# A decoder trunk on one core: the attention sweep's turns stand one chunk of scores later, its distance table is made in slices, its stores wait a tile later, and the expert stage's GpSimd program is written out

## The chip, the cores and the metric

The kernel runs on one core of one Trainium2 chip. The metric is the device time of one execution in microseconds (us), the median of the runs shown. One more execution was taken by the hardware profiler; all rows below come from it. The engines are named as the profile names them: PE (TensorE; PEld is its weight load), DVE (VectorE), ACT (ScalarE), POOL (GpSimd) and SP (SyncE, which issues most transfers).

## The reference, cut to what matters

One layer of a decoder trunk on 2048 tokens of width 1024. The change touches two of its stages.

```python
# causal differential attention with a distance bias, 4 heads, 2 score maps each
s = einsum('bhmqd,bhmkd->bhmqk', qb, k) * scale
s = s - slopes[None, :, None, None, None] * dist        # dist = query - key, -inf above the diagonal
p = softmax(s, axis=-1)
attn = p[:, :, 0] - lam * p[:, :, 1]
o = einsum('bhqk,bhkd->bhqd', attn, v)                   # then rmsnorm of o, stored
# mixture of experts: tokens sorted by expert into blocks of 128 rows
n_blocks = (a_ + MOE_BLOCK - 1) // MOE_BLOCK + N_EXPERTS
hid = silu(xb @ w_g[e]) * (xb @ w_u[e]);  y = hid @ w_d[e]
y_out = segment_sum(ys[dest] * gate, tok)                # added to the residual rows
```

## The kernel before, in words

The kernel is a chain of stages, each a block in which all engines have a program of their own and meet by semaphores: front, mid, `diff_phase` (the sweep), out, cross, route, `expert_phase`, combine. Each engine runs its program strictly in order, so an instruction that waits holds everything behind it.

**The sweep** handles N = 64 query tiles: 4 heads of NT = 16 tiles of 128 queries. Tile n has number i = n % 16 in its head; its scores cover (i + 1) * 128 keys in chunks of up to 512, so tiles 0 to 3 have one chunk, 4 to 7 two, 8 to 11 three and 12 to 15 four; 160 chunks in all. In this text "narrow" tiles have one or two chunks and "wide" ones three or four, and "step n" is all that the programs do while the scores of tile n are made. For chunk (n, k):

- PE makes the scores of both maps (`score`, L1346, three accumulating pairs of matmuls into `sps`, two chunks deep).
- DVE adds the distance bias from `tab` and keeps the running minimum (`bias`, L1281, one instruction for each map), writing `pr[n % 3]`. Before the first bias of tile n it waits until all turns of tile n - 3 are done, since they read the same `pr` (L1324).
- ACT takes the exponentials of the whole tile in two instructions (`exps`, L1183), a step later.
- DVE makes the mixing weight (`weights`, L1288, which waits for the result of tile n - 3 because of `r` and `l`), then joins the two maps chunk by chunk (`join`, L1295), two steps later: the joins of tile n - 2 stand between the biases of tile n.
- PE transposes the joined chunk (`turn`, L1374, into one of two `tps` banks), ACT copies it out (`copy`, L1189), and PE multiplies it with the values (`weigh`, L1382). `weigh` stands one or two turns behind.
- ACT scales and squares the finished row block (`result`, L1196), POOL normalises it (`finish`, L1159), SP stores it (`store`, L1119).

Between the chunks PE also does 84 **parts** of another computation (`of_memory`, L1394): M and Q are transposes, K is the key/value projection of the memory, F and V fold it into two weight matrices. They use the same two `tps` banks; ACT copies them out (`part_out`), for F and V DVE makes the low half (`part_low`), SP loads their weights (`after_part`) and stores F and V. The next head's queries, keys and values are loaded on SP's queue by `head`.

The order of it all is written by hand in one generator and, for each engine, in a loop of its own:

```python
for n in range(N + 2):
    s = chunks(n % NT) if n < N else 0
    t = chunks((n - 2) % NT) if n >= 2 else 0
    for x in range(max(s, t)):
        if x < s: yield "S", n, n % NT, x
        if x < t: yield "T", n - 2, (n - 2) % NT, x
```

On PE a "T" is kept until the next "S" and turned right behind that score. So the turn of (n - 2, k) stands behind score (n, k + 1).

**The table** `tab[0]` is made by POOL at the sweep's start over all 2048 columns (L1152 to L1156); DVE's first bias waits for it. Two later heads use it scaled by 0.0625 (L1179).

**The expert stage** runs NBLK = 47 blocks of 128 rows; the last of them hold no rows and PE leaves out their large matmuls. For each block POOL fetches the rows by an indirect DMA (`gather`), copies the gate column (`gates`), and adds the finished block to the residual in memory by a second indirect DMA (`scatter`), each of which waits until the one before has landed. POOL's body is a hardware loop over pairs of blocks, and each DMA's index column is first copied to a small tile of its own (L2185, L2204).

Of the kernel before, what the change touches and what calls it, by code (L numbers as in the profile page):

```python
# [30 lines left out]
P = 128  # L31
# [907 lines left out]
def diff_phase(nc, c, hi_d, lo_d, vd_d, gain, lambdas, mixed, mem, w_cq, w_ckv, w_co, wqk_d, wvo_d):  # L939
# [4 lines left out]
    BACK = SEQ - P  # L944

# [44 lines left out]
    def bank_uses():  # L990

        late = []
        for what, n, i, k in steps():
            if what == "S":
                yield from late
                late = []
                for part in parts_at(first(n) + k):
                    yield part
            else:
                late.append((n, k))  # L1000
                if n >= N - 2:
                    yield from late
                    late = []

    uses = list(bank_uses())
# [3 lines left out]
    with ExitStack() as ctx:  # L1009
# [40 lines left out]
        with nc.Block() as block:  # L1050
            @block.sync
            def _(sp):
# [84 lines left out]
                for n in range(N + 3):  # L1137
# [12 lines left out]
            def _(pool):  # L1150
                o = Order(pool, pool_step)
                o(pool.iota(tab[1][:], [[1, SEQ]], base=-BACK, channel_multiplier=-1, allow_small_or_imprecise_dtypes=True))  # L1152
                o(pool.affine_select(out=tab[1][:], in_=tab[1][:], compare_op=ALU.is_ge, fill=NEG, base=BACK,
                                     pattern=[[-1, SEQ]], channel_multiplier=1))
                o(pool.tensor_scalar(tab[0][:], tab[1][:], 0.25 * DQK ** 0.5, None, ALU.mult))
                pool.sem_inc(tab_ok, 1)  # L1156
# [25 lines left out]
            def _(act):  # L1182
# [6 lines left out]
                def copy(n, i, k):  # L1189
# [4 lines left out]
                    act.activation(aT[:, g % 4, 0:b, :], tps[:, bank[n, k], 0:b, :], ACT.Copy).then_inc(a_out, 1)  # L1194
# [46 lines left out]
                for n in range(N + 2):  # L1241
                    turns = [(n - 2, (n - 2) % NT, k) for k in range(chunks((n - 2) % NT))] if n >= 2 else []
# [9 lines left out]
                    for x in range(4):  # L1252
                        if n < N and x < chunks(n % NT):
                            for part in parts_at(first(n) + x):
                                part_out(part)
                        if x < len(turns):
                            copy(*turns[x])
                        if x == 1 and 1 <= n <= N:
# [6 lines left out]
            def _(dve):  # L1265
# [50 lines left out]
                for what, n, i, k in steps():  # L1316
                    if what == "S":
# [3 lines left out]
                        if i == k == 0:  # L1321
                            dve.wait_ge(tab_ok, n // NT + 1)
# [22 lines left out]
            def _(pe):  # L1345
# [16 lines left out]
                def bank_free(use):  # L1362
# [8 lines left out]
                    else:  # L1371
                        pe.wait_ge(a_out, first(last[0]) + last[1] + 1)

                def turn(n, i, k):  # L1374
                    g = first(n) + k
                    pe.wait_ge(joined, g + 1)
                    bank_free((n, k))
                    for b in range(width(i, k) // P):
                        last = pe.transpose(tps[:, bank[n, k], b, :], pr[n % 3][0][:, k * W + b * P:k * W + (b + 1) * P], c.ident[:])  # L1379
# [46 lines left out]
                ready, behind = [], []  # L1426

                def turn_ready():
                    while ready:
                        turn(*ready[0])  # L1430
                        behind.append(ready.pop(0))
                        if len(behind) > (2 if chunks(behind[-1][1]) > 1 else 1):
                            weigh(*behind.pop(0))

                for what, n, i, k in steps():
                    if what == "S":
                        score(n, i, k)
                        turn_ready()
                        for part in parts_at(first(n) + k):
                            of_memory(part)  # L1440
                    else:
                        ready.append((n, i, k))
                        if n >= N - 2:
                            turn_ready()
                for where in behind:
                    weigh(*where)
# [641 lines left out]
def expert_phase(nc, c, h4, w_gate, w_up, w_down, rows, outs, weight, table, x3, raw, first_in):  # L2088
# [13 lines left out]
    with ExitStack() as ctx:  # L2102
# [3 lines left out]
        idx = [sb(f"idx{u}", [P, 1], I32) for u in range(2)]  # L2106
# [4 lines left out]
        oidx = [sb(f"oidx{u}", [P, 1], I32) for u in range(2)]  # L2111
# [6 lines left out]
        gu_dma, dn_dma, gu_raw, dn_raw, idx_ok, pool_go, y_out, passed, gate_ok = (sem(n) for n in (  # L2118
            "gu_dma", "dn_dma", "gu_raw", "dn_raw", "idx_ok", "pool_go", "y_out", "passed", "gate_ok"))
        out_idx_ok, y_free = sem("out_idx_ok"), sem("y_free")  # L2120
# [19 lines left out]
        with nc.Block() as block:  # L2140
# [39 lines left out]
            def _(pool):  # L2180
                def gather(b, u):
# [382 lines left out]
```

## Time and profile before

| what | value |
|---|---|
| median of 3 runs | 2884.12 us (2881.39 to 2891.96) |
| the profiled execution | 2884.46 us, its span 2882.4 us |
| granted TensorE clock, mean | 0.937 of full speed |
| busy share of the span | PE 87%, PEld 73%, DVE 42%, ACT 34%, POOL 15% |
| sweep, first to last matmul | 722.9 to 1309.6 us |
| expert stage, first transpose to the combine stage | 2042.0 to 2832.7 us |

The span runs from the first to the last instruction of the profiled execution; 2.1 us of its time lie around it. A wait in square brackets in a row is the idle time of that engine right before the instruction, with what ended it.

### The profile page before, as it was taken

How to read it: one execution, taken by the hardware profiler on the slowest of the kernel's cores; microseconds unless marked ns; L12 is line 12 of the kernel's file. 1: busy time of each engine (PE TensorE's matmuls, PEld its weight loads, DVE VectorE, ACT ScalarE, POOL GpSimd, SP SyncE). 2: the span in 40 equal slices, each digit the busy share in tenths (PEclk: the TensorE clock that was granted, in tenths of full speed). 3: DMA queues.
4: the chain of work that ended last, by engine and by line, in shares of the span. 5: the costliest groups of instructions: out<-in, count | busy, mean ns of one | idle time of the engine just before them, and what ended most of it. 6: DMA issues, size and time to landing. Idle time of an engine off the chain costs nothing. (4 is left out here: it accounts for less than half of the span.)

```text
span 2882.4 us, 40495 instructions
## 1 busy us (share of the span) xinstructions
PE 2516.5 (87%) x14176; PEld 2099.5 (73%) x14176; DVE 1212.8 (42%) x2171; ACT 973.8 (34%) x1801; POOL 429.3 (15%) x714
## 2 busy tenths in 40 slices
PE   7999789998697988887995999995799999999950
PEld 6888688887586766556884888884688888888840
DVE  4222233333554657563211333334455554545432
ACT  4222221121553556553001222221244443434332
POOL 1000011111313132211000000000121222122232
PEclk9999899999798989998997999997799999999975
DMA  6333334443513142235534221223365776566357
GB/s 203 145 125 117 141 140 149 164 161 100 198 50 112 57 139 67 100 106 194 209 118 162 88 87 58 87 81 124 123 203 170 233 233 203 176 198 225 101 112 259
DMA packets 202276, 412.06 MB, mean 143 GB/s; under 512 B 18448, under 2 KB 96560, under 8 KB 200240
## 3 DMA queue, kind: packets, MB, share of 16 engines
q1 hardware_dynamic: 186320, 352.83, 35.1%
q0 software_dynamic: 13536, 49.29, 7.1%
q10 hardware_dynamic: 2304, 8.39, 0.7%
q8 instruction: 74, 1.21, 0.2%
q14 instruction: 42, 0.34, 0.0%
HBM read 276.77 MB, written 133.69 MB: 142 GB/s over the span
## 5 line engine op out<-in xcount | busy, mean ns | idle before, releaser
L2348 PE MATMUL exp_gups<-exp_wh,exp_xT 128*128 128x512 f32 x624 | 250.8, 402 | 4.8 <-DVE exp_wl L2300 3.5
L2349 PE MATMUL exp_gups<-exp_wl,exp_xT 128*128 128x512 f32 x624 | 247.2, 396 | 0.0
L2350 PE MATMUL exp_gups<-exp_wh,exp_xT 128*128 128x512 f32 x624 | 247.1, 396 | 0.0
L2300 DVE TENSOR_TENSOR exp_wl<-raw,exp_wh 128x1024 fp32r<-128x1024 f32 x192 | 220.9, 1220 | 20.4 <-ACT exp_wh L2253 19.3
L844 PE MATMUL mid_job<-hts,mid_w 128*128 128x256 f32 x1536 | 192.0, 283 | 18.0 <-POOLq L645 10.0
L844 PEld LDWEIGHTS mid_job<-hts,mid_w 128*128 128x128 f32 x1536 | 185.3, 190 | 21.0 <-DVE mid_w L737 10.5
L1593 PE MATMUL cross_sc<-wqk,cross_hT 128*128 128x512 f32 x768 | 185.3, 401 | 2.0 <-DVE cross_hT L1762 2.0
L445 PE MATMUL front_job<-front_w,hts 128*128 128x512 f32 x768 | 184.8, 398 | 1.8 <-DVE hts L355 1.4
L2253 ACT ACTIVATE exp_wh<-raw 128x1024 fp32r<-128x1024 f32 x192 | 185.5, 1053 | 1.4 <-issue 0.4
L1593 PE MATMUL cross_acc<-cross_wvo,cross_pT 128*128 128x512 f32 x768 | 179.5, 393 | 0.0
L1593 PEld LDWEIGHTS cross_sc<-wqk,cross_hT 128*128 128x128 f32 x768 | 145.8, 192 | 35.5 <-DVE cross_hT L1762 2.4
L445 PEld LDWEIGHTS front_job<-front_w,hts 128*128 128x128 f32 x768 | 143.8, 190 | 35.4 <-DVE hts L355 1.8
L1593 PE MATMUL out_acc<-out_w,out_oT 128*128 128x512 f32 x720 | 166.9, 391 | 0.0
L1593 PEld LDWEIGHTS cross_acc<-cross_wvo,cross_pT 128*128 128x128 f32 x768 | 143.8, 189 | 29.4
L1186 ACT ACTIVATE diff_pr<-diff_pr,diff_nmx 128x128 f32<-128x128 f32 (+15 forms) x128 | 152.5, 1191 | 8.5 <-DVE diff_nmx L1283 8.5
L1391 PE MATMUL diff_ops<-diff_v,diff_aT 128*128 128x128 f32 x1088 | 154.4, 284 | 0.0
L1593 PEld LDWEIGHTS out_acc<-out_w,out_oT 128*128 128x128 f32 x720 | 134.1, 188 | 27.2
L1283 DVE CUSTOM_DVE_ANT_0 diff_pr<-diff_sps,diff_tab,diff_nmx 128x512 f32<-128x512 f32 (+2 forms) x192 | 117.1, 647 | 73.3 <-PE diff_sps L1358 73.1
L1379 PE MATMUL diff_tps<-all_ident,diff_pr 128*128 128x128 f32 x544 | 96.7, 295 | 54.0 <-DVE diff_pr L1297 53.2
L1391 PEld LDWEIGHTS diff_ops<-diff_v,diff_aT 128*128 128x128 f32 x1088 | 141.8, 201 | 0.0
L2348 PEld LDWEIGHTS exp_gups<-exp_wh,exp_xT 128*128 128x128 f32 x624 | 117.7, 189 | 32.5 <-DVE exp_wl L2300 3.9
L2350 PEld LDWEIGHTS exp_gups<-exp_wh,exp_xT 128*128 128x128 f32 x624 | 117.6, 188 | 28.8
(309 smaller groups left out, 4392.7 us busy)
## 6 DMA issues: line engine op xcount, KB each, us to landing
raw<-in_w_e_gate SPq DMA_DIRECT2D x16, 2048.0 KB, 13.3
raw<-in_w_e_up SPq DMA_DIRECT2D x16, 2048.0 KB, 18.1
raw<-in_w_e_down SPq DMA_DIRECT2D x16, 2048.0 KB, 9.0
hl<-hts SPq DMA_DIRECT2D x8, 2048.0 KB, 10.4
hts<-hl SPq DMA_DIRECT2D x7, 2048.0 KB, 10.6
front_xin<-in_x SPq DMA_DIRECT2D x16, 512.0 KB, 5.5
hi_d<-mid_qk_hi SPq DMA_DIRECT2D x32, 256.0 KB, 3.6
lo_d<-mid_qk_lo SPq DMA_DIRECT2D x32, 256.0 KB, 4.0
```

Source lines behind the costliest of these rows:

```text
L445: last = pe.matmul(job[:, j % 4, :], hts[t // 2 % 2][:, a, k, (t % 2) * P:(t % 2 + 1) * P], w[:, b, k, col:col + 512], start=(k == 0 and a ...
L844: last = pe.matmul(job[:, (6 * n + h + h // 2) % 3, m * GT:(m + 1) * GT], w[:, a, k, cols], buffer(n)[:, b, k, :], start=(k == 0 and a == ...
L1186: act.activation(pr[w][m][:, 0:(i + 1) * P], pr[w][m][:, 0:(i + 1) * P], ACT.Exp, scale=-1.0, bias=nmx[w][:, m, chunks(i) - 1:chunks(i)], ...
L1283: dve.tensor_tensor_reduce(pr[w][m][:, cols], sps[:, 2 * ((first(n) + k) % 2) + m, 0:width(i, k)], tab[n // NT % 2][:, at:at + width(i, k) ...
L1379: last = pe.transpose(tps[:, bank[n, k], b, :], pr[n % 3][0][:, k * W + b * P:k * W + (b + 1) * P], c.ident[:])
L1391: last = pe.matmul(ops[:, n % 2, 0:DV], aT[:, g % 4, b, :], v[n // NT % 2][:, t, :], start=(t == 0), stop=(t == i))
L1593: last = pe.matmul(dst, left[:, a, k, :], right[:, b, k, cols], start=(n == 0), stop=(n == len(passes) - 1))
L2253: act.activation(wh[:, cols], raw[:, cols], ACT.Copy).then_inc(s[name], 1)
L2300: dve.tensor_tensor(wl[:, cols], raw[:, cols], wh[:, cols].bitcast(F32), ALU.subtract).then_inc(s[name], 1)
L2348: pe.matmul(dst, left[:, 0, k, :], wh[:, cols], start=first, stop=False)
L2349: pe.matmul(dst, left[:, 0, k, :], wl[:, cols], start=False, stop=False)
L2350: return pe.matmul(dst, left[:, 1, k, :], wh[:, cols], start=False, stop=last)
```

## The change

Three edits in the sweep and one in the expert stage.

1. **Turns.** One generator, `matrix_order`, now says in which order PE scores, turns, weighs and does parts, and in which step each falls. A "T" waits until one further "S" has passed, so that the turn of (n - 2, k) stands behind score (n, k + 2). Turns of tile n - 3 that are still open at the first score of tile n are done there at once, since DVE's bias of tile n needs them. ACT's copies and parts follow the same order, its second `exps` of a step stands ahead of the fourth item (or the last), and `result` stands at the end of the step in which PE's last `weigh` of that tile falls.
2. **Table.** POOL makes it in four slices of 512 columns, the diagonal's slice first; DVE waits for one slice more at tiles 0, 4, 8 and 12 of the first head.
3. **Stores.** SP's `store` and the load of the next head stand a tile later against the parts' loads and stores; the head load itself follows store 16 or 32, not 17 or 33.
4. **Experts.** POOL's program is unrolled for all 47 blocks; the two index copies and their semaphores are gone, the DMAs take their indices from the table's column.

```diff
-            if what == "S":
-                yield from late
+                now = n
+                yield now, "S", (n, i, k)
+                while waiting and waiting[0][0] <= n - 3:
+                    ready.append(waiting.pop(0))
+                yield from turns(now)
+                ready.extend(waiting)
+                waiting.clear()
                 for part in parts_at(first(n) + k):
-                    yield part
+                    yield now, "U", part
             else:
-                late.append((n, k))
+                waiting.append((n, i, k))
...
-                    if n >= 3:
-                        store(n - 3)
-                        if (n - 3) % NT == 1 and NT <= n - 3 < (HEADS - 1) * NT:
-                            head((n - 3) // NT + 1)
+                    if n >= 4:
+                        store(n - 4)
+                        if n % NT == 4 and NT < n < (HEADS - 1) * NT:
+                            head(n // NT + 1)
...
+                for x in range(SLICES):
+                    at = SEQ - (x + 1) * SLICE
+                    here = slice(at, at + SLICE)
+                    o(pool.iota(tab[1][:, here], [[1, SLICE]], base=at - BACK, channel_multiplier=-1, allow_small_or_imprecise_dtypes=True))
+                    if x == 0:
+                        o(pool.affine_select(out=tab[1][:, here], in_=tab[1][:, here], compare_op=ALU.is_ge, fill=NEG, base=BACK - at,
+                                             pattern=[[-1, SLICE]], channel_multiplier=1))
+                    pool.tensor_scalar(tab[0][:, here], tab[1][:, here], 0.25 * DQK ** 0.5, None, ALU.mult).then_inc(tab_ok, 1)
...
-                    if n >= 3:
-                        result(n - 3)
+                    for now, what, where in order:
+                        if now == n and what == "W" and where[2] == chunks(where[1]) - 1 and where[0] < N - 1:
+                            result(where[0])
...
-                    pool.tensor_copy(idx[u][:], rows[:, bass.ds(b, 1)]).then_inc(idx_ok, 1)
-                    pool.wait_ge(idx_ok, b + 1)
-                    pool.sem_inc(pool_go, 1)
-                    pool.indirect_dma_start(out=xg[u][:], out_offset=None, in_=h4[:, :],
-                                            in_offset=bass.IndirectOffsetOnAxis(ap=idx[u][:, 0:1], axis=0)
-                                            ).then_inc(x_in[u], 16)
+                    pool.indirect_dma_start(out=xg[b % 2][:], out_offset=None, in_=h4[:, :],
+                                            in_offset=bass.IndirectOffsetOnAxis(ap=rows[:, b:b + 1], axis=0)
+                                            ).then_inc(x_in[b % 2], 16)
...
-                    pool.tensor_copy(oidx[u][:], outs[:, bass.ds(b, 1)]).then_inc(out_idx_ok, 1)
-                    pool.wait_ge(out_idx_ok, b + 1)
```

**Place 1: PE, step 28** (second head, its first four-chunk tile). `diff_sps` are scores, `diff_tps` from `all_ident` turns (pr1 is tile 25, pr2 tile 26), `diff_ops` weighs, `diff_tps` from `diff_wch` a K part. Before, from behind the tile's first score:

```order
L1379 MATMUL diff_tps<-all_ident,diff_pr10 128x128 x2
L1391 MATMUL diff_ops<-diff_v1,diff_aT 128x128 x4
L1358 MATMUL diff_sps<-diff_qk_hi1 128x512 x2
L1358 MATMUL diff_sps<-diff_qk_lo1,diff_qk_hi1 128x512 x2
L1358 MATMUL diff_sps<-diff_qk_hi1,diff_qk_lo1 128x512 x2
L1379 MATMUL diff_tps<-all_ident,diff_pr20 128x128 x4
L1391 MATMUL diff_ops<-diff_v1,diff_aT 128x128 x4
L1408 MATMUL diff_tps<-diff_memT_or_wqT,diff_wch0 128x128 x8
```

Now, from the same point to the first turn of tile 26:

```order
L1410 MATMUL diff_tps<-all_ident,diff_pr10 128x128 x4
L1422 MATMUL diff_ops<-diff_v1,diff_aT 128x128
L1410 MATMUL diff_tps<-all_ident,diff_pr10 128x128 x2
L1422 MATMUL diff_ops<-diff_v1,diff_aT 128x128 x4
L1389 MATMUL diff_sps<-diff_qk_hi1 128x512 x2
L1389 MATMUL diff_sps<-diff_qk_lo1,diff_qk_hi1 128x512 x2
L1389 MATMUL diff_sps<-diff_qk_hi1,diff_qk_lo1 128x512 x2
L1439 MATMUL diff_tps<-diff_memT_or_wqT,diff_wch0 128x128 x8
L1389 MATMUL diff_sps<-diff_qk_hi1 128x512 x2
L1389 MATMUL diff_sps<-diff_qk_lo1,diff_qk_hi1 128x512 x2
L1389 MATMUL diff_sps<-diff_qk_hi1,diff_qk_lo1 128x512 x2
L1410 MATMUL diff_tps<-all_ident,diff_pr20 128x128 x4
```

The turn of (26, 0) moved from behind the second score of tile 28 to behind the third, and two turns with their weighs now stand behind the tile's first score.

**Place 2: ACT, steps 19 and 20** (second head, one- and two-chunk tiles). `diff_pr` are the exponentials of tile n - 1 (pr0 tile 18, pr1 tile 19), `diff_aT` the copies, `diff_kvT` a K part, `diff_o_sb` and `diff_sq` the result (o_sb1 tile 16, o_sb2 tile 17, o_sb0 tile 15). Before:

```order
L1186 ACTIVATE diff_pr00,diff_l0<-diff_pr00,diff_nmx0 128x384
L1225 ACTIVATE diff_kvT<-diff_tps 128x128
L1194 ACTIVATE diff_aT<-diff_tps 128x256
L1186 ACTIVATE diff_pr01,diff_l0<-diff_pr01,diff_nmx0 128x384
L1201 ACTIVATE diff_o_sb1<-diff_ops,diff_r1 128x128
L1203 ACTIVATE diff_sq1,diff_ss1<-diff_o_sb1 128x128
L1186 ACTIVATE diff_pr10,diff_l1<-diff_pr10,diff_nmx1 128x512
```

Now:

```order
L1213 ACTIVATE diff_pr00,diff_l0<-diff_pr00,diff_nmx0 128x384
L1221 ACTIVATE diff_aT<-diff_tps 128x128
L1213 ACTIVATE diff_pr01,diff_l0<-diff_pr01,diff_nmx0 128x384
L1252 ACTIVATE diff_kvT<-diff_tps 128x128
L1213 ACTIVATE diff_pr10,diff_l1<-diff_pr10,diff_nmx1 128x512
L1221 ACTIVATE diff_aT<-diff_tps 128x256
L1213 ACTIVATE diff_pr11,diff_l1<-diff_pr11,diff_nmx1 128x512
L1252 ACTIVATE diff_kvT<-diff_tps 128x128
L1228 ACTIVATE diff_o_sb0<-diff_ops,diff_r0 128x128
```

The result of tile 16, which stood between the exponentials of tiles 18 and 19, stands behind those of tile 20 now, and that of tile 15 behind those of tile 19.

**Place 3: POOL, one block of the expert stage.** Now, the written-out row of three that repeats:

```order
L2202 DMA exp_xg0<-h4,rows 128x1024
L2211 COPY exp_gcol0<-weight 128x1
L2221 DMA x3<-exp_y1,outs 2176x1024
L2202 DMA exp_xg1<-h4,rows 128x1024
L2211 COPY exp_gcol1<-weight 128x1
```

Before, the tail of its program behind the loop, with a copy ahead of each DMA:

```order
L2197 COPY exp_gcol1<-weight 128x1
L2204 COPY exp_oidx0<-outs 128x1
L2209 DMA x3<-exp_y0,exp_oidx0 2176x1024
L2197 COPY exp_gcol0<-weight 128x1
L2204 COPY exp_oidx1<-outs 128x1
L2209 DMA x3<-exp_y1,exp_oidx1 2176x1024
```

The index copies between the landing of one scatter and the issue of the next are gone; the order of gather, gate and scatter is the same.

## Rows read from the trace of the kernel before

**Rows 1.** Windows of the sweep: from:to, length, PE busy (instructions), granted clock, DMA share, GB/s

```profile
869.00:926.70 57.70, 39.73 (x259) 0.85 0.41 127
...
1023.00:1071.40 48.40, 36.58 (x191) 0.75 0.51 162
...
1165.00:1210.40 45.40, 32.50 (x179) 0.92 0.27 92
...
722.88:1309.60 586.72, 491.01 (x3376) 0.92 0.31 101
```

**Rows 2.** Waits of the whole sweep: who <- whom: us in total, times, longest

```profile
PE diff_tps L1379 <- DVE diff_pr L1297: 53.2, 50, 3.4
...
DVE diff_pr L1283 <- PE diff_tps L1379: 78.2, 30, 12.9
...
ACT diff_o_sb L1201 <- PE diff_ops L1391: 51.6, 15, 6.1
```

**Rows 3.** The same PE wait by stretch: 738 to 778, 869, 1023, 1165, 1292

```profile
PE diff_tps L1379 <- DVE diff_pr L1297: 8.1, 5, 2.1
...
PE diff_tps L1379 <- DVE diff_pr L1297: 5.5, 3, 3.0
...
PE diff_tps L1379 <- DVE diff_pr L1297: 3.3, 4, 1.7
...
PE diff_tps L1379 <- DVE diff_pr L1297: 5.0, 4, 1.7
...
PE diff_tps L1379 <- DVE diff_pr L1297: 1.6, 3, 0.9
```

**Rows 4.** Timeline of PE and DVE in step 28: start, us, engine line op, idle before

```profile
958.92 0.51 PE L1358 MATMUL diff_sps<-diff_qk_hi 64*128 64x512 f32 x2
...
960.62 0.66 PE L1379 MATMUL diff_tps<-all_ident,diff_pr 128*128 128x128 f32 x4 [0.74 <-DVE diff_pr L1297]
...
962.00 1.95 PE L1408 MATMUL diff_tps<-diff_memT_or_wqT,diff_wch 128*128 128x128 f32 x16
...
958.13 0.69 DVE L1283 CUSTOM_DVE_ANT_0 diff_pr<-diff_sps,diff_tab 128x512 f32<-128x512 f32 x1 [2.02 <-PE diff_tps L1379]
...
959.81 0.75 DVE L1297 SCALAR_TENSOR_TENSOR diff_pr<-diff_pr,diff_mixw 128x512 f32<-128x512 f32 x1
```

**Rows 5.** Timeline of a head's start, steps 20 to 23, of five engines

```profile
878.37 5.37 POOL L1179 TENSOR_SCALAR diff_tab<-diff_tab 128x2048 f32<-128x2048 f32 x1
...
878.33 4.08 DVE L1297 SCALAR_TENSOR_TENSOR diff_pr<-diff_pr,diff_mixw 128x384 f32<-128x384 f32 x1
...
883.84 0.37 ACT L1201 ACTIVATE diff_o_sb<-diff_ops,diff_r 128x128 f32<-128x128 f32 x1 [6.09 <-PE diff_ops L1391]
...
894.24 0.52 SPq L1057 DMA_DIRECT2D diff_qk_hi<-hi_d  x1
...
915.26 0.98 PE L1408 MATMUL diff_tps<-diff_memT_or_wqT,diff_wch 128*128 128x128 f32 x3 [7.63 <-issue]
```

**Rows 6.** Timeline of the sweep's start, DVE and PE

```profile
726.02 0.29 DVE L1283 CUSTOM_DVE_ANT_0 diff_pr<-diff_sps,diff_tab 128x128 f32<-128x128 f32 x1 [15.56 <-POOLq L1156]
...
732.63 0.47 PE L1379 MATMUL diff_tps<-all_ident,diff_pr 128*128 128x128 f32 x1 [3.44 <-DVE diff_pr L1297]
...
738.43 0.80 PE L1358 MATMUL diff_sps<-diff_qk_hi 64*128 64x512 f32 x2 [5.33 <-DMA diff_qk_lo<-lo_d]
```

**Rows 7.** Expert stage: a window (busy PE, PEld, DVE, ACT, POOL; clock, DMA), then timeline

```profile
2040.00:2752.00 712.00, 704.71 (x3253) 572.39 (x3254) 349.21 (x386) 294.81 (x387) 137.44 (x193) 0.99 0.60 190
...
2761.49 0.75 DVE L2309 TENSOR_SCALAR exp_y<-exp_yps,exp_gcol 128x512 f32<-128x512 f32 x1 [4.54 <-PE exp_yps L2350]
...
2763.11 1.61 POOL L2209 DMA_INDIRECT x<-exp_y,exp_oidx  x1 [1.50 <-DVE exp_y L2309]
...
2820.18 0.18 POOL L2204 COPY exp_oidx<-outs 128x1 int32<-128x1 int32 x1 [4.59 <-DMA x<-exp_y,exp_oidx]
2821.19 1.57 POOL L2209 DMA_INDIRECT x<-exp_y,exp_oidx  x1 [0.82 <-POOL exp_oidx L2204]
```

More of the change, by code:

```diff
@@ L988, in stored_part, with matrix_order, turns @@
         return folded.index(part)
-    def bank_uses():
-        late = []
+    def matrix_order():
+        waiting, ready, behind = [], [], []
+        def turns(now):
+            while ready:
+                where = ready.pop(0)
+                yield now, "T", where
+                behind.append(where)
+                if len(behind) > (2 if chunks(where[1]) > 1 else 1):
+                    yield now, "W", behind.pop(0)
+        now = 0
         for what, n, i, k in steps():
             if what == "S":
-                yield from late
-                late = []
+                now = n
[5 more added lines that the diff above has]
+                waiting.clear()
                 for part in parts_at(first(n) + k):
-                    yield part
+                    yield now, "U", part
             else:
-                late.append((n, k))
+                waiting.append((n, i, k))
                 if n >= N - 2:
-                    yield from late
-                    late = []
-    uses = list(bank_uses())
+                    now = n + 2
+                    ready.extend(waiting)
+                    waiting.clear()
+                    yield from turns(now)
+        for where in behind:
+            yield now, "W", where
+    order = list(matrix_order())
+    uses = [where for now, what, where in order if what in "TU"]
     bank = {use: n % 2 for n, use in enumerate(uses)}
@@ L1251, in _ @@
                         exps(n - 1, (n - 1) % NT, 0)
[L1252 to L1258, printed above, removed]
-                            exps(n - 1, (n - 1) % NT, 1)
-                    if n >= 3:
-                        result(n - 3)
+                    turned_now = [(what, where) for now, what, where in order if now == n and what in "TU"]
+                    for x, (what, where) in enumerate(turned_now):
+                        if x == min(3, len(turned_now) - 1) and 1 <= n <= N:
+                            exps(n - 1, (n - 1) % NT, 1)
+                        if what == "T":
+                            copy(*where)
+                        else:
+                            part_out(where)
+                    if not turned_now and 1 <= n <= N:
+                        exps(n - 1, (n - 1) % NT, 1)
+                    for now, what, where in order:
+                        if now == n and what == "W" and where[2] == chunks(where[1]) - 1 and where[0] < N - 1:
+                            result(where[0])
                 result(N - 1)
@@ L1424, in of_memory @@
                     last.then_inc(fold_mm, 1)
[L1426 to L1435, printed above, removed]
-                    if what == "S":
[L1437 to L1440, printed above, removed]
-                    else:
[L1442 to L1446, printed above, removed]
+                for now, what, where in order:
+                    if what == "S":
+                        score(*where)
+                    elif what == "T":
+                        turn(*where)
+                    elif what == "W":
+                        weigh(*where)
+                    else:
+                        of_memory(where)
 def out_phase(nc, c, x, mixed, w_out, x2, wqk, wqk_d):
```

75 lines of the change are left out of this document (31 added, 44 removed).

## The prediction

> **What bounds the kernel now.** I read the page first, then each stage that the change touches in windows, then the waits of PE there, and the timeline last. The sweep runs from 722.9 to 1309.6 us. PE is busy 491 of its 586.7 us at a mean granted clock of 0.92 [rows 1]; no other engine comes near that. So the sweep is PE's, and what counts is where PE stands still, 96 us in all. The largest part has one name: the turn waits for the join, 50 times, 53.2 us [rows 2]. By stretch [rows 3] 8.1 of it fall between 738 and 778, then 5.5, 3.3 and 5.0 into the starts of heads two, three and four, and 1.6 behind the last scores; 3.4 is the very first turn [rows 6]. The remaining 26.3 us are the wide tiles.
>
> Why a wide tile waits is in step 28 [rows 4]. DVE may not bias tile 28 before tile 25 is turned: the bias starts at 958.13 with PE as releaser. Behind two biases and the weight the join of (26, 0) starts at 959.81 and takes 0.75, so it ends at 960.56. PE has nothing to do meanwhile but the next score, from 958.92 to 959.88 (0.9 us), and then stands 0.74 until 960.62. Turn and weigh behind it take until the K part at 962.00, 0.5 and 0.9, the part 1.9.
>
> The starts of the later heads are the other place. Three windows of 57.7, 48.4 and 45.4 us hold 18.0, 11.8 and 12.9 us of idle PE and the clock falls to 0.85, 0.75 and 0.92 [rows 1]. There ACT, in order, holds the exponentials of the next tile behind the result of an older one, whose last weigh PE has behind a turn that needs younger exponentials: ACT sat 6.09 us before one such result [rows 5], 51.6 us in 15 places in the sweep [rows 2]. In the second head a transfer is added: the load issued at 894.24 is by its shapes 5 MB long, and the K weights behind it let PE go on only at 915.26, after 7.63 us [rows 5].
>
> In the expert stage PE is busy 704.7 of 712 us between 2040 and 2752 [rows 7]; POOL there is free. Then come eight blocks without rows, and the chain is scatter to scatter: the one at 2763.11 waits for DVE's y, and from it to the last at 2821.19 are 8 steps of 7.26 us [rows 7].
>
> **The change part by part.**
>
> *Turns in wide tiles.* The joins keep their place on DVE, the turn gets one more score, and often a part, ahead of it. I replay step 28 in the new order. PE turns the last chunk of tile 25 as soon as DVE has joined it; DVE's first bias starts then and the join of (26, 0) ends 960.56 - 958.13 = 2.43 later. PE does meanwhile one weigh (0.9), one score (0.9), here the K part (1.9) and another score (0.9): 4.6 us with a part, 2.7 without. Both are above 2.43, so the wait goes. The third score needs the first bias pair, 1.3 us (1.68 from its start to the join's, less 0.4 for the weight), against weigh and score, 1.8: covered by 0.5. What is added: behind a tile's first score two turns with a weigh between stand, so the first bias starts some 1.4 us later (0.5 turn, 0.9 weigh). In a wide tile DVE's cycle is four times (1.3 + 0.75) plus 0.4, plus 0.5 for the turn that it waits for, 9.1; PE's without any part is four times (0.9 + 0.5 + 0.9), 9.2. With parts PE has 1 to 4 us more. So DVE can take the delay, but in tiles without parts barely. If nothing remains I gain 26.3; if each added 1.4 us in the 23 tiles that now have such a pair comes through where nothing was covered, I lose 32. The second would need DVE without slack everywhere, and it waits for PE 78.2 us on turns alone [rows 2], so I take four fifths of the first: **21 us**, with 5 to 26 as bounds.
>
> *Results and starts of the later heads.* ACT no longer sits before a result ahead of the exponentials. But DVE's weight of tile n - 2 needs the result of tile n - 5, and that now stands at the end of a step, behind a part that PE makes after its last score: copy of the part (0.75, taken as a join's), result 0.37, weight 0.4, join 0.75 and the gaps give some 2.3 us from the part's end, against one score of 0.9 on PE, so about 1.5 us of wait stay at four or so tiles of each head. Third head: 11.8 falls to about 6.4, gain 5.4. Fourth: 12.9 to 5.9, gain 7. Second: the load stands behind store 16 instead of 17; the work of steps 19 to 21 up to its K part, without the waits on results, ends by my replay at 881.9, the result of 16 at 882.6, but POOL, which scales the table (5.37) from about 880, normalises it only then, some 2 us. That puts the issue at 887.7 instead of 894.24, 6.5 earlier, and landing with it, as the 21 us between issue and 915.26 are transfer. But behind that stall PE now has one turn and weigh more to do (1.2), and the results of tiles 15 to 18 behind the K part cost 1.8. Gain 3.5. Together **16 us**. Bounds: nothing, if ACT only meets the same wait later, and 42.7, if all idle time of the three windows goes.
>
> *That scaling* shows in the rows as a clash: DVE's join of 384 columns at 878.33 took 4.08 us, while POOL scaled the table from 878.37 for 5.37; a join of 512 columns takes 0.75 [rows 4, 5]. The Trainium skill says in SBUF — State Buffer, "Who interferes with whom", that a DVE instruction with two SBUF inputs contends with a GpSimd instruction that reads SBUF, and that the loser blocks fully. By that rule the clash is moved, not removed: the scaling comes some 2 us later and meets the join of the next tile, 3.3 us as before. By the row alone the join gets away. As the load in the second head decides when PE goes on, the sum is the same by both.
>
> *Table in slices.* DVE's first bias waited until 726.02 for the table, 15.56 us; PE's first matmul is at 722.9. A quarter of the table needs about a quarter of POOL's time and is ready before the scores, so the first bias starts some 2.4 us earlier. The cover: PE then stands at its fifth tile until 738.43 for a transfer, 5.33 us, with all before it done [rows 6]. **0**; if the cover were gone, 2.4.
>
> *Turns between 738 and 778.* 8.1 us of waits in five narrow or three-chunk tiles [rows 3]. There DVE's cycle (4.5 us and a turn) is as long as PE's; I take **3**, of 0 to 8.
>
> *Stores a tile later.* SP's queue lets the parts' loads and stores pass sooner by a tile; a store costs nothing itself, since POOL needs `fin` back two tiles later. Its worth is in the 16 above.
>
> *Expert stage.* In each of the eight steps the index copy goes. It starts at 2820.18 and the scatter at 2821.19, 1.01 apart; where y was late, the scatter started 0.87 after y's end (2761.49 + 0.75 to 2763.11) [rows 7]. So the issue's own lead remains and only some 0.15 to 0.2 is saved, 8 times 0.2, and 0.3 at the first gather: **2 us**. Bounds: 0, and 8 times 1.01 = 8.1, if the lead can run before the landing.
>
> Sum: 21 + 16 + 0 + 3 + 2 = 42. The profiled execution took 2884.46, the median of the runs is 2884.12, so it stands for them. 2884.5 - 42 = **2842.5 us**, 1.5% faster. A difference under 0.5% (14.4 us) I count as none, about what a measurement of this kernel can tell.
>
> **The rivals.**
>
> *DVE becomes the bound.* For it: the pairs of turns delay each tile's first bias, and 9.1 against 9.2 is no slack. Against: the parts. If the 16 four-chunk tiles each keep their wait and pay half a pair, the first term is 5 and the head starts give 5: gain 15, 2870.
>
> *The results turn against it (slower).* DVE's weight waits for a result placed later. It is one wait in each of the 16 two-chunk tiles; priced like ACT's longest, 6.09 [rows 5], it costs 97 us against 42, net 55 slower, 2940. It decides from 2.6 us for each such tile above the 1.5 that I counted. Against it: the chain above comes to 2.3, hardly to 8.
>
> *The clock stays up.* In the three head starts PE was busy 39.7, 36.6 and 32.5 us at 0.85, 0.75 and 0.92 [rows 1]: 6.0 + 9.1 + 2.6 = 18 us are the clock's. If the shorter stalls keep it at 2.4 GHz, the gain is 60, 2824. The Trainium skill holds, in TensorE: Matmul & The Clock Gate, "Part 1: The HAM clock gate", that the clock follows how busy PE has been; by that rule some of this comes. I leave it out of the sum, since the second head's stall stays long.
>
> *The change does nothing:* the turn waits only move to weighs or scores, 2882. The replay of step 28 speaks against it.
>
> **How the numbers follow.** Forecast (gain 25 to 55) 0.60, clock and more (over 55) 0.13, DVE bound (gain about 15, 0.09 of it over the bound) 0.14, nothing 0.07, slower 0.06. Faster: 0.60 + 0.13 + 0.09 = 0.82; same 0.12; slower 0.06. The range leaves out the tails beyond 74 us of gain and below 14: 2810 to 2870. The likeliest case alone spans 2829 to 2860.
>
> **What would show it.** Right: the wait of the turn for the join falls from 53 to under 25 us in the sweep; ACT's wait before its results falls well below 51.6; the sweep's end comes at about 1270; the second load of a head starts some 6 us earlier against its head; the scatters stand 7.0 to 7.1 apart; 738.43 does not move. Wrong: waits of PE's scores for the bias, of the turns for joins in narrow tiles above 3 us each, a longer stall for the K weights, or a POOL program that waits for its code in the last blocks.

## The result, and the profile after

| | median (us) | lowest to highest | against before |
|---|---|---|---|
| before | 2883.99 (4 runs) | 2881.39 to 2891.96 | |
| changed | 2804.89 (4 runs) | 2803.78 to 2808.96 | 0.9724 (0.9708 to 0.9739) |

The kernel is 79 us faster; I forecast 42 and a range that ended at 74. The direction was right, the size was not. The profiled execution took 2808.96 us, span 2806.9, 75.5 less than the span before. It splits by the first matmuls of the stages: sweep 61.0, expert stage to the combine stage 16.0, sweep's start 0.6, combine 0.5; the out stage gave back 1.8 and cross and route 0.9.

**The sweep by stretch.** I cut it where a tile's first score starts: tiles 0 to 11, 12 to 19, 20 to 24, 25 to 35, 36 to 41, 42 to 51, 52 to 57, 58 to the end. So the third, fifth and seventh row hold the starts of heads two, three and four; the others but the first hold wide tiles. Windows of the kernel before (from:to, length, busy time of PE, PEld, DVE, ACT, POOL, granted clock, DMA share, GB/s):

```profile
722.88:799.20 76.32, 56.54 (x384) 44.56 (x385) 43.70 (x141) 43.44 (x112) 26.56 (x37) 0.78 0.56 186
799.20:873.06 73.86, 69.28 (x555) 60.03 (x555) 41.75 (x120) 39.63 (x86) 15.29 (x28) 0.98 0.15 43
873.06:928.12 55.06, 37.16 (x241) 30.78 (x241) 22.60 (x62) 18.93 (x56) 17.45 (x25) 0.85 0.42 132
928.12:1027.27 99.15, 91.69 (x706) 76.57 (x706) 60.96 (x174) 57.90 (x122) 20.95 (x40) 0.98 0.20 61
1027.27:1082.62 55.35, 42.72 (x233) 32.03 (x232) 29.80 (x87) 27.79 (x73) 19.12 (x29) 0.78 0.50 161
1082.62:1167.06 84.44, 75.84 (x555) 60.27 (x554) 58.00 (x164) 57.20 (x117) 19.85 (x36) 1.00 0.19 64
1167.06:1221.45 54.39, 40.79 (x225) 25.89 (x224) 31.22 (x95) 26.59 (x69) 14.35 (x28) 0.94 0.31 106
1221.45:1309.60 88.15, 76.99 (x489) 53.90 (x488) 54.71 (x143) 51.27 (x96) 18.31 (x35) 0.98 0.28 96
```

The same tiles in the changed kernel, and its whole sweep, the last row of [rows 1]:

```profile
722.26:787.94 65.68, 52.70 (x378) 41.19 (x379) 43.34 (x141) 41.55 (x108) 22.59 (x35) 0.83 0.64 214
787.94:856.90 68.96, 68.19 (x561) 59.18 (x560) 41.87 (x120) 41.55 (x92) 15.05 (x32) 1.00 0.17 47
856.90:905.65 48.75, 31.38 (x233) 25.96 (x233) 20.80 (x62) 18.06 (x51) 15.48 (x21) 0.86 0.48 149
905.65:997.30 91.65, 90.45 (x713) 75.91 (x712) 60.68 (x174) 58.06 (x128) 20.56 (x44) 1.00 0.22 66
997.30:1037.83 40.53, 33.55 (x222) 24.83 (x221) 29.23 (x86) 23.84 (x61) 17.34 (x25) 0.96 0.64 206
1037.83:1118.27 80.44, 76.78 (x565) 61.49 (x564) 57.66 (x164) 59.36 (x123) 18.04 (x38) 1.00 0.23 73
1118.27:1168.61 50.34, 40.34 (x215) 25.75 (x214) 31.14 (x95) 26.19 (x67) 13.83 (x27) 0.93 0.33 111
1168.61:1248.10 79.49, 76.24 (x499) 54.06 (x498) 55.17 (x143) 50.86 (x98) 19.36 (x39) 1.00 0.32 110
...
722.26:1248.10 525.84, 469.63 (x3376) 368.38 (x3376) 339.90 (x983) 319.46 (x724) 142.25 (x260) 0.96 0.35 112
```

Read length less PE busy: the idle time of the whole sweep falls from 95.7 to 56.2 us, by 39.5; my terms for the sweep came to 40. But PE's busy time falls too, from 491.0 to 469.6, for the same 3376 matmuls: 21.4 us that no term held. Nearly all of them are the clock. The stretches of the sweep granted 1.2 GHz add up to 91.0 us before (12 of them) and 46.4 after (5), and PE was busy for 68.0 and 28.0 us of them. If that work takes half as long at 2.4 GHz, the 40 us fewer are some 20 saved, an estimate; the other 1.4 stay open.

Waits of the changed sweep, who <- whom: us in total, times, longest ([rows 2] has those of before):

```profile
DVE diff_pr L1312 <- PE diff_tps L1410: 86.6, 49, 5.4
...
DVE diff_r L1320 <- ACT diff_o_sb L1228: 47.5, 12, 17.7
...
PE diff_tps L1410 <- DVE diff_pr L1326: 24.6, 24, 5.0
...
ACT diff_o_sb L1228 <- PE diff_ops L1422: 2.5, 5, 1.4
```

The turn waits 24.6 us for the join instead of 53.2, and ACT's wait before a result went from 51.6 to 2.5. In its place DVE's weight now waits for the result, 47.5 us in 12 places: the wait my slower rival named, but at head starts alone. The longest, 17.7 at 897.0, is PE's wait for the K weights passed on; the other 11 are 2.7 on average.

The second head's start, each engine from its own timeline ([rows 5]), and the start of the sweep ([rows 6]):

```profile
864.37 5.37 POOL L1206 TENSOR_SCALAR diff_tab<-diff_tab 128x2048 f32<-128x2048 f32 x1
...
866.02 1.99 DVE L1321 SCALAR_TENSOR_TENSOR diff_mixw<-diff_l,diff_neglam,diff_r 128x1 f32<-128x1 f32 x1
868.05 0.75 DVE L1326 SCALAR_TENSOR_TENSOR diff_pr<-diff_pr,diff_mixw 128x512 f32<-128x512 f32 x1
...
875.05 0.17 DVE L1320 RECIPROCAL diff_r<-diff_l 128x2 f32<-128x2 f32 x1 [4.20 <-ACT diff_o_sb L1228]
...
872.29 0.52 SPq L1080 DMA_DIRECT2D diff_qk_hi<-hi_d  x1
...
892.63 3.75 PE L1439 MATMUL diff_tps<-diff_memT_or_wqT,diff_wch 128*128 128x128 f32 x16 [12.85 <-issue]
...
723.33 0.29 DVE L1312 CUSTOM_DVE_ANT_0 diff_pr<-diff_sps,diff_tab 128x128 f32<-128x128 f32 x1 [13.78 <-PE diff_sps L1389]
...
731.46 0.47 PE L1410 MATMUL diff_tps<-all_ident,diff_pr 128*128 128x128 f32 x1 [4.96 <-DVE diff_pr L1326]
737.13 0.80 PE L1389 MATMUL diff_sps<-diff_qk_hi 64*128 64x512 f32 x2 [5.19 <-DMA diff_qk_lo<-lo_d]
```

**The expert stage.** PE is at work without a break and at full clock in both kernels, so a window of 600 us counts how fast it goes. First the kernel before, then the changed one:

```profile
2100.00:2700.00 600.00, 600.00 (x2785) 487.79 (x2784) 304.83 (x337) 256.24 (x337) 119.98 (x165) 1.00 0.64 204
```

```profile
2041.00:2641.00 600.00, 600.00 (x2852) 499.96 (x2850) 311.32 (x344) 259.82 (x342) 103.77 (x102) 1.00 0.65 206
```

The same instructions, 2.4% more of them in the same time. Starts of neighbouring gate and up matmuls lie 233.3 ns apart before and 227.2 after (mean of 1782 and 1781 distances, those over 250 ns left out). The tail, the steps behind the last block with rows, was my whole term, and it is not shorter. Its scatters on POOL:

```profile
2687.25 1.60 POOL L2221 DMA_INDIRECT x<-exp_y,outs  x1 [5.23 <-DVE exp_y L2310]
...
2746.05 1.54 POOL L2221 DMA_INDIRECT x<-exp_y,outs  x1 [5.43 <-DMA x<-exp_y,outs]
```

Eight steps take 58.80 us, 7.35 each, against 58.08 and 7.26 [rows 7]. One of the eight is an odd one of 8.64. Over the profiled executions of all kernels here, the ten with the new POOL program have 6.97 to 7.35 a step, 7.09 on average, and the four with the old one 7.03 to 7.26, 7.12 on average: the program makes no difference that shows.

### The profile page after: what moved, and what is told of

Read it like the earlier page. It is cut to its first block and busy times, and to the rows that moved or that the text cites. A ratio compares the mean times of both kernels' runs of the same rounds, so it can differ in the third digit from the quotient of the medians.

```text
span 2806.9 us, 40017 instructions
## 1 busy us (share of the span) xinstructions
PE 2480.0 (88%) x14176; PEld 2086.0 (74%) x14176; DVE 1209.5 (43%) x2171; ACT 970.6 (35%) x1801; POOL 395.2 (14%) x626
## 5 line engine op out<-in xcount | busy, mean ns | idle before, releaser
L2349 PE MATMUL exp_gups<-exp_wh,exp_xT 128*128 128x512 f32 x624 | 247.8, 397 | 4.7 <-DVE exp_wl L2301 3.5
L2351 PE MATMUL exp_gups<-exp_wh,exp_xT 128*128 128x512 f32 x624 | 244.2, 391 | 0.0
L844 PEld LDWEIGHTS mid_job<-hts,mid_w 128*128 128x128 f32 x1536 | 185.6, 190 | 20.6 <-POOLq L645 10.2
L2221 POOL DMA_INDIRECT x<-exp_y,outs x47 | 75.2, 1599 | 592.8 <-DVE exp_y L2310 537.5
L1422 PEld LDWEIGHTS diff_ops<-diff_v,diff_aT 128*128 128x128 f32 x1088 | 135.8, 194 | 0.1
L2350 PEld LDWEIGHTS exp_gups<-exp_wl,exp_xT 128*128 128x128 f32 x624 | 118.0, 189 | 23.4
```

The costliest lines, as they stand in the source:

```text
L844: last = pe.matmul(job[:, (6 * n + h + h // 2) % 3, m * GT:(m + 1) * GT], w[:, a, k, cols], buffer(n)[:, b, k, :], start=(k == 0 and a == ...
L1422: last = pe.matmul(ops[:, n % 2, 0:DV], aT[:, g % 4, b, :], v[n // NT % 2][:, t, :], start=(t == 0), stop=(t == i))
L2221: pool.indirect_dma_start(out=x3[:, :], out_offset=bass.IndirectOffsetOnAxis(ap=outs[:, b:b + 1], axis=0), in_=y[b % 2][:], in_offset=None ...
L2349: pe.matmul(dst, left[:, 0, k, :], wh[:, cols], start=first, stop=False)
L2350: pe.matmul(dst, left[:, 0, k, :], wl[:, cols], start=False, stop=False)
L2351: return pe.matmul(dst, left[:, 1, k, :], wh[:, cols], start=False, stop=last)
```

## The experiments

Two things stood unexplained: what quickens PE in the expert stage, and how much of the sweep is order, stores, table and clock.

### 1 and 2. The place of two tiles

In the built program four one-column index tiles are gone, which took 32 bytes each of every partition. Two of them stood ahead of xT and hT, the weights of the large matmuls, so these lie 64 bytes lower. `place_only` makes that move and nothing else; `pad_back` takes it back in the changed kernel.

```diff
-        idx = [sb(f"idx{u}", [P, 1], I32) for u in range(2)]
         xT = sb("xT", [P, 2, KC, P], F32R)
...
         gcol = [sb(f"gcol{u}", [P, 1]) for u in range(2)]
+        idx = [sb(f"idx{u}", [P, 1], I32) for u in range(2)]
```

> The kernel before, with nothing changed but the place of four one-column tiles of the expert stage: the index columns stand behind all other tiles, so that xT and hT lie 64 bytes lower in each partition, as they do in the changed kernel. In the two profiles the large matmuls of the expert stage follow each other every 233.3 ns before and every 227.2 ns after, some 2,800 of them. Theory P (placement: the weights of a matmul and its moving rows now lie at the same offset modulo 512 bytes): cadence 227 ns, 16 to 17 us faster than before, about 2867. Rival Q (the written-out POOL program and the missing copies make PE's operands come faster): cadence stays 233 and the time stays at 2884.

```diff
+        unused = sb("unused", [P, 16])
         xT = sb("xT", [P, 2, KC, P], F32R)
```

> The changed kernel with 64 unused bytes in each partition ahead of xT, so that xT and hT lie where they lay in the kernel before; POOL's program stays written out. Theory P: cadence back to 233 ns, 16 us slower than the changed kernel, about 2821. Rival Q: 2805, cadence 227.

Measured: 2867.13 us (0.9943 of before, 0.9926 to 0.9959) and 2820.68 (0.9782, 0.9765 to 0.9798). That is 16.6 faster than before and 15.8 slower than the changed kernel. The windows of `place_only` and of `pad_back`:

```profile
2104.00:2704.00 600.00, 600.00 (x2851) 499.94 (x2850) 311.36 (x344) 259.80 (x342) 123.00 (x170) 1.00 0.65 206
```

```profile
2041.00:2641.00 600.00, 600.00 (x2783) 487.69 (x2782) 304.70 (x337) 256.22 (x337) 101.14 (x99) 1.00 0.64 204
```

2851 matmuls with the old POOL program (170 instructions there), 2783 with the new one (99). The place does it all, and the POOL program nothing.

### 3 and 4. Order and stores

Both take parts of the change over into the kernel before: `order_stores` edits 1 and 3, `stores_only` edit 3 alone.

> The kernel before with the new order of turns, weighs, copies and results, and with the stores a tile later; the table is made whole and the expert stage is the old one. Theory (the order does it): the sweep becomes about 61 us shorter, of which some 39 are idle time of PE and some 22 stretches at half the clock that no longer come; the time is about 2825. Rival (the table in slices or the expert stage does a good part of the sweep's gain, for instance the 7.7 us at the start): above 2833. A third (the transfer at the fifth tile covers the table, as I forecast): within 1 us of what the changed kernel with a whole table would give.

> The kernel before with the stores and the load of the next head a tile later, and nothing else. I gave this edit nothing by itself. Theory: 2884, within 3 us; the load of the second head starts about where it did, as it follows store 16 instead of 17. Rival: the parts' weights come sooner, and up to 10 us of PE's waits go; or POOL, which needs its output tile back, waits for the later stores, and it is a few us slower.

Measured: `order_stores` 2822.3 (0.9791, 0.9774 to 0.9807), its sweep 523.9 us in the profile, 50.9 of them at half clock. It is 61.5 faster than before, and with the 16.6 of the placement that makes 2805.7, against 2804.89: slices and the new POOL program together are worth 0.8 us, which is no measurable difference. `stores_only` 2874.4 (0.9976, 0.9965 to 0.9987), 9 us below the 2883.77 of before in medians and 7 by the ratio, whose interval means 4 to 10. Most of the gain in its profile lies in one place, tiles 20 to 24, whose window is followed here by the first issue of the next head's load and by the K part behind it:

```profile
872.57:917.76 45.19, 34.93 (x240) 28.77 (x240) 22.60 (x62) 18.93 (x56) 17.38 (x25) 0.89 0.51 160
...
886.72 0.53 SPq L1057 DMA_DIRECT2D diff_qk_hi<-hi_d  x1
...
907.00 2.02 PE L1408 MATMUL diff_tps<-diff_memT_or_wqT,diff_wch 128*128 128x128 f32 x16
```

45.2 us where before had 55.1. The load of the next head keeps its place among the parts' loads, in step 20 of either kernel, and the K weights stand behind it in both; only the store ahead of it is that of tile 16 instead of 17. So it is issued at 886.72 instead of 894.24, 7.0 us earlier against tile 20's first score, the K weights behind it land at 906.9 instead of 915.2, and the wait of 7.63 is gone. The rival of that run was right, and the edit isn't free of effect, as I had thought. The new order without the late stores wasn't tried. By my reading of the programs, which no run shows, SP would wait to store a tile whose last weigh PE has behind a part, and the store that frees that part's buffer stands behind it on SP.

### 5 and 6. Other offsets

`aligned` puts unused bytes ahead of tiles in front, mid and cross; two probes shift more pairs.

```diff
+        pad_f = sb("pad_f", [P, 16])
         w = sb("w", [P, 2, KC, W1], F32R)
...
+        pad_m = sb("pad_m", [P, 16])
         w = sb("w", [P, 2, KC, W2], F32R)
...
-        hT3, pT = (sb(n, [P, 2, KC, P], F32R) for n in ("hT3", "pT"))
+        pad_h = sb("pad_h", [P, 96])
+        hT3 = sb("hT3", [P, 2, KC, P], F32R)
+        pad_p = sb("pad_p", [P, 32])
+        pT = sb("pT", [P, 2, KC, P], F32R)
```

> The changed kernel with unused bytes ahead of the weights of front (64) and mid (64) and ahead of hT3 (384) and pT (128) in cross: now the two operands of every large matmul of mid and cross lie at the same offset modulo 512 in a partition; in front they do for a quarter of the weight's rows (its row is 12416 bytes, 128 over a multiple of 512). Theory (same offset, fast cadence): the scores' matmuls of cross follow each other every 227 ns where it was 232 (768 of them, 4 us), those of mid every 113 instead of 118 (1536, 7.7 us) and 227 instead of 233 (384, 2.3 us), front gains 1: about 15 us faster than the changed kernel, 2790. Rival (the place matters in the expert stage alone, or other engines bound mid): 2800 to 2805.

> The changed kernel with other unused bytes: the offset of a matmul's weights against its moving rows, modulo 512, becomes 256 for gate and up (it was 0), 384 for down (0), 32 for out (0), 192 for the scores of cross (128), 256 for the second product of cross (0). Theory in its narrow form (only offset 0 is fast): all five at 231 to 234 ns. In a wider form (a multiple of 256 is enough): gate and up and the second product of cross stay at 227. Rival (the absolute address counts): some pattern that the difference doesn't explain.

> As the first probe, with the differences 448 for gate and up, 32 for down, 128 for out, 384 for the scores of cross, 288 for the second product of cross. Narrow form: all at 231 to 234 ns. If the penalty grows with the distance, 448 and 32 are nearest to 227.

Measured: `aligned` 2800.44 (0.9711, 0.9695 to 0.9727), 4.4 below the changed kernel and 10 short of the expectation. The 768 scores' matmuls of cross came from 232.3 to 227.0 ns, 4.1 us in all, as expected. The rest missed: the 1536 matmuls of mid with 256 columns, for which the expectation had 113 ns, came to 120 instead of 118, the 384 with 512 columns from 233.4 to 228.7 and not to 227, and front's stayed at 232. Mid as a whole was no shorter. The time lies where the rival had it, but not for its first reason: the place matters outside the expert stage too. The probes: 2808.93 and 2817.95, one run each. Mean distance between starts of 512-column matmuls, by the offset of the weights against the moving rows modulo 512, from the profiles of before, of the changed kernel and of these three:

```
offset   ns (where)
   0     227.0 (out), 227.3 (cross 2nd), 227.2 (gate/up, down), 227.0 (scores of cross, aligned)
  32     233.3 (out), 232.8 (down)
  64     233.3 (gate/up, down, before)
 128     232.3 (scores of cross), 232.3 (out)
 192     229.0 (scores of cross)
 256     227.6 (gate/up), 227.3 (cross 2nd)
 288     233.4 (cross 2nd)
 384     232.4 (down), 232.3 (scores of cross)
 448     228.8 (gate/up)
```

The wider form holds: 0 and 256 are alike, 192 and 448 too, and what counts is the difference modulo 256. It is each pair's own: in the first probe gate and up (256) stayed fast while down (384) became slow. Mid's matmuls of 512 columns fit at 64 (233.4), 320 (233.3) and 448 (228.9); at 0 they are the one exception, 228.7. Why it is so, and why a difference of 32 costs 6 ns and one of 192 only 2, no run here tells.

The Trainium skill says in TensorE: Matmul & The Clock Gate, "Step-by-step: what each phase is for", that streaming rows and weights come through two independent read ports, so that loading the next weights takes no read bandwidth from the running matmul. That gives no reason for a tile's place to matter. Here it does, and the measurement decides: 2785 and 2851 matmuls in 600 us with nothing but the place of tiles changed.

### 7. Turns in narrow steps alone

```diff
-                while waiting and waiting[0][0] <= n - 3:
+                while waiting and (waiting[0][0] <= n - 3 or chunks(i) > 2):
```

> The changed kernel, with turns standing behind the second further score in the steps of one- and two-chunk tiles alone; in the steps of three- and four-chunk tiles a turn stands behind the next score, as before. My forecast had 21 us for the turns in wide tiles, and the stage's anchors in the two traces give 19.7 there without the clock. Theory (terms as forecast): 20 us slower than the changed kernel, about 2825, the waits of turns for joins some 20 us above 24.6. Rival (the gain in wide tiles came from what is around the turns, results and stores, not from their distance): within 5 us of 2805.

Measured: 2844.57 (0.987, 0.9855 to 0.9886), 39.7 slower than the changed kernel; the turn's wait is back at 56.6 us:

```profile
PE diff_tps L1410 <- DVE diff_pr L1326: 56.6, 55, 5.1
```

The four wide stretches take 73.4, 99.0, 86.1 and 86.0 us, together 24 more than in the changed kernel, near my term of 21 and inside its bound of 26. The rest is the three-chunk tiles at the heads' starts (10.4) and the first stretch (3). So the distance of the turns in wide steps is worth 40, not the 20 of that run's expectation.

### 8. The next head's load a step later

```diff
-                        if n % NT == 4 and NT < n < (HEADS - 1) * NT:
+                        if n % NT == 5 and NT < n < (HEADS - 1) * NT:
```

> The changed kernel with the load of the next head one step later on SP's queue (behind store 17 and 33 instead of 16 and 32). In the changed kernel PE waits 12.85 us for the K weights that stand behind that load. Theory (my working of the second head: the load's start sets when PE goes on): the load starts 5 to 8 us later, and the time grows by 3 to 8, about 2810. Rival (another K part waits in its place, as its weights pass ahead of the load now): 2800 to 2806.

Measured: 2804.73 (0.9737, 0.9722 to 0.9753), no difference. Windows of tiles 20 to 24 and 25 to 35, and a K part in the second:

```profile
855.70:889.81 34.11, 28.84 (x233) 23.92 (x232) 20.79 (x62) 18.05 (x51) 15.45 (x21) 1.00 0.44 148
889.81:988.83 99.02, 92.18 (x713) 77.51 (x712) 60.69 (x174) 58.00 (x128) 20.48 (x44) 0.97 0.28 83
...
897.32 3.55 PE L1439 MATMUL diff_tps<-diff_memT_or_wqT,diff_wch 128*128 128x128 f32 x16 [5.62 <-issue]
```

The first is 14.6 us shorter than in the changed kernel, the second 7.4 longer, with a wait of 5.62 for the next K weights. In the third head the load is late as well: tiles 42 to 51 take 85.4 instead of 80.4. The rival was right: the stall moves to the next part that stands behind the load.

### 9 and 10. Keeping PE busy while it waits

```diff
+                def fill(use, times):
+                    for _ in range(times):
+                        pe.transpose(tps[:, bank[use], 0, :], c.ident[:], c.ident[:])
...
```

> The changed kernel with useless transposes of the identity on PE in four places where it only waited: 60 before the sweep's first score (it waited 11.3 us there), 20 each before the first turn (4.96) and before tile 4's first score (5.2), and 80 before the K part behind the long transfer (12.85). They write to a bank that the next item overwrites; no wait is taken away. At 0.12 us each at full clock they end inside the waits. Theory (the clock fell because PE stood still): of the 22.5 us at half clock from 722 to 744.8 and the 13.6 from 884.8 to 898.4 most goes, and PE gets through the work behind both waits 3.9 and 2.9 us sooner: 7 us faster, 2798. Rival (the low stretches have another cause, such as the transfers): no change; if the fillers run at half clock all the time, they overrun and it is up to 10 us slower.

> The run with useless transposes again, now so many that they last until the awaited transfers land: 40, 34, 46 and 115 of them. With the shorter fills the clock still fell 2 to 3 us after PE ran dry (from 739.3 and 892.9, for 6.9 us each), and nothing was gained. Theory (the clock falls because PE stands still): both stretches go, PE gets through the work behind them 3.4 us sooner each, less 1 to 2 us by which fillers overrun: 4 to 6 us faster than the changed kernel, about 2800. Rival (PE's work behind these waits is not what sets the time there): 2803 to 2805 with the stretches gone.

Measured: `fill` 2803.33 (0.9722, 0.9705 to 0.9738), no difference, though its two low stretches shrank from 22.6 and 13.7 us to 6.8 each; `fill_full` 2798.09 (0.971, 0.9696 to 0.9725), 6.8 below the changed kernel in medians, though the two intervals overlap. The K part behind the long transfer, in `fill` and in `fill_full`:

```profile
881.86 8.95 PE L1407 MATMUL diff_tps<-all_ident 128*128 128x128 f32 x80
895.24 3.78 PE L1447 MATMUL diff_tps<-diff_memT_or_wqT,diff_wch 128*128 128x128 f32 x16 [4.43 <-DMA diff_wch<-in_w_ckv]
```

```profile
890.88 2.05 PE L1447 MATMUL diff_tps<-diff_memT_or_wqT,diff_wch 128*128 128x128 f32 x16 [0.66 <-DMA diff_wch<-in_w_ckv]
```

Behind 4.43 us of rest the part takes 3.78, behind 0.66 it takes 2.05. Filled to the end, the stretches at 1.2 GHz at the sweep's start and in the second head are gone, clock 1.00 in both:

```profile
721.72:785.68 63.96, 56.85 (x457) 46.16 (x457) 43.68 (x141) 41.30 (x108) 22.43 (x35) 1.00 0.65 219
854.64:902.19 47.55, 41.63 (x348) 36.46 (x348) 20.79 (x62) 18.05 (x51) 15.46 (x21) 1.00 0.50 153
```

In these two places the low clock came from PE standing still. The transfers behind which it fell are the same, so they are not its cause. By the windows the two stretches are 1.7 and 1.2 us shorter than in the changed kernel, and the way from the first score to the out stage is 4.3 shorter; the rest of the 6.8 does not lie in the sweep.

### 11. All that helped

> The changed kernel with the fills of the run before, 384 unused bytes ahead of hT3 and 128 ahead of pT in cross (offsets equal modulo 512), and 128 unused bytes ahead of mid's weights, where the 256-column matmuls ran at 113 to 114 ns in the second probe (118 in the changed kernel, 120 with equal offsets). Theory: 4 us in cross, 3 in mid, 4 to 6 by the clock: 11 to 13 us faster than the changed kernel, 2792 to 2794. Rival: the clock's part gives nothing: 2798.

Measured: 2793.51 (0.9692, 0.9679 to 0.9706), 11.4 below the changed kernel, the fastest of all. The 256-column matmuls of mid came to 113 and 114 ns in 835 of 1466 distances and stayed at 117 to 119 in most others; the scores of cross came to 227.0.

## Why the prediction was wrong, point by point

*Wide tiles, 21 us.* Right: the four wide stretches lost 22.9 us of idle time, and `narrow_only`, without their new distance, is 24 us longer in them. They also lost 10.2 us at half clock, worth 5. In step 28 no wait is left, as the replay had it.

*Starts of the later heads, 16 us.* Too high: idle time fell by 9.8 (0.5, 5.7 and 3.6 from the windows, where I had 3.5, 5.4 and 7). The clock gave some 11 more, 8 of it in the third head, by the work that PE did at 1.2 GHz. The second head's idle gain of 3.5 didn't come: its load starts 4.4 us earlier against the head's first score (36.6 behind it, 41.0 before), not 6.5, and PE reaches the K part sooner, so its wait grows from 7.63 to 12.85. DVE's wait for results, which I put at 1.5 us each, is up to 4.20 in that head ahead of the stall, and up to 4.45 in the fourth.

*The scaling of the table.* POOL scaled from 864.37 to 869.74, before it normalised the tile on which the load at 872.29 waits, as I had it. The clash stayed, but for one instruction alone: DVE's weight, of one column, took 1.99 us there and 0.22 at its next turn. The join at 868.05, with both inputs in SBUF and inside POOL's 5.37 us by the trace, took its 0.75. The rule that I had drawn from the Trainium skill (SBUF — State Buffer, "Who interferes with whom") agrees with the first of the two and not with the second. It cost 1.8 us instead of 3.3.

*Table in slices, 0.* Right: DVE starts at 723.33, and PE still waits 5.19 for the transfer, at 737.13.

*Turns between 738 and 778, 3 us.* Tiles 0 to 11 lost 6.8 of idle time and 3.8 of busy time: low by half.

*Stores.* Their worth was to lie in the 16 as a load that comes 6.5 us earlier. Alone they make it 7.0 earlier and bring 7 to 9 us (`stores_only`), so that run's expectation, no effect, was wrong. How much of that the new order keeps can't be told, as it wasn't run without them.

*Expert stage, 2 us.* The step failed. The tail gave nothing, and 16 us came from a cause I had not looked for: "PE is busy 704.7 of 712 us" was read as a stage that nothing can shorten. Busy is not at its peak; the removal of four tiles moved the operands of 2,800 matmuls, 6 ns each.

*The clock.* It stood among the rivals with 18 us, for the head starts, and 0.13. Some 20 came: 11 there, 5 in the wide tiles, 3.5 in tiles 0 to 11. Leaving it out of the sum was the other step that failed, and its reason was too narrow: the second head's stall did stay long, and that stretch kept its 0.86, but the third head went from 0.78 to 0.96 and the wide tiles to 1.00. The Trainium skill's rule that I had named (TensorE: Matmul & The Clock Gate, "Part 1: The HAM clock gate") agrees with the fills: the clock follows how busy PE has been.

The sum anew: 39.5 idle, 21.4 of PE's busy time, nearly all clock, 16 placement, 1.1 at the sweep's start and in the last stage, less 2.7 in between: 75.3 of the 75.5 between the spans.

## What to carry to other kernels

When a change adds or drops a tile, compare where every later matmul operand lies; here weights and moving rows of 512 columns went up to 2.7% faster at the same offset modulo 256, and the test is a few unused bytes. Price a removed wait twice, as idle time and as what the clock does behind it: here each 2 us of idle brought 1 more. A transfer on an ordered queue moves its stall to whatever stands behind it, so ask which part that is before moving it.

## What was unexpected in the hardware

A tile's address changes PE's pace: 227.0 to 233.4 ns for the same 512-column matmul, by the table above. For 256 columns the order is another one: 120 ns in mid with weights and moving rows at the same offset, 118 with the weights 64 bytes below, and with them 64 above 113 to 114 in 57% of the distances in `best` and 65% in the second probe, 117 to 119 in most others.
